# Moving the condition vectors of a two-block transformer out of the attention stages and into the feed-forward stage

**Profile.** The page is one execution under the profiler, slowest core; times in us unless marked ns, Lnnn a source line. Parts: engine busy times, 40 slices in busy tenths (PEclk is TensorE's granted clock), DMA queues, the critical chain, the costliest instruction groups (busy, mean ns, idle before and its releaser), DMA issues.

```text
span 1716.5 us, 24774 instructions
## 1 busy us (share of the span) xinstructions
PE 1375.1 (80%) x10737; PEld 857.7 (50%) x10737; DVE 655.6 (38%) x1116; ACT 163.1 (10%) x413; POOL 5.0 (0%) x10
## 2 busy tenths in 40 slices
PE   6898998676667756675776667667999999999997
PEld 4797854222212212221222122215777999999997
DVE  2647553501100101110011001106547777877775
ACT  2013320100000000000000000001422000120001
POOL 1000000000000000000000000000000000000000
PEclk8998999988888878878888888889999999999999
DMA  9989959999999999999999999997953654524541
GB/s 402 365 329 420 424 209 400 405 431 431 432 431 431 431 431 432 431 431 431 431 432 431 431 431 431 432 430 303 414 245 122 234 197 170 217 89 160 208 181 64
DMA packets 46847, 590.16 MB, mean 344 GB/s; under 512 B 5392, under 2 KB 7856, under 8 KB 9664
## 3 DMA queue, kind: packets, MB, share of 16 engines
q1 hardware_dynamic: 43184, 583.89, 81.7%
q10 hardware_dynamic: 3600, 5.34, 1.0%
HBM read 586.58 MB, written 2.62 MB: 343 GB/s over the span
## 4 chain that ended last, share of the span: by engine, by line
DMA 50%; PE 44%; DVE 4%; ACT 1%; issue 1%; SPq 0%; DVEq 0%; ACTq 0%
DMA ring<-in_w 45%; PE ps L2064 5%; PE ps L2059 4%; PE ps L2060 4%; PE ps L1574 4%; PE ps L1865 3%; PE ps L1753 3%; PE ps L1512 3%; PE ps L1886 3%; PE ps L2075 2%; PE ps L2074 2%; PE ps L2073 2%; DMA ring<-in_w_in 2%; DMA ring<-in_w_ada 2%; DVE ring_parts L823 1%
## 5 line engine op out<-in xcount | busy, mean ns | idle before, releaser
L1865 PE MATMUL ps<-ring,mixT 128*32 128x512 f32 x2016 | 297.3, 725 | 164.7 <-DMA ring<-in_w 163.7
L1886 PE MATMUL ps<-ring,arena 128*32 128x512 f32 x1024 | 171.9, 807 | 108.2 <-DMA ring<-in_w 98.1
L1865 PEld LDWEIGHTS ps<-ring,mixT 128*32 128x32 f32 x2016 | 61.6, 121 | 374.1 <-issue 192.5
L1199 DVE TENSOR_TENSOR arena<-arena,ps 128x512 f32<-128x512 f32 x16 | 11.0, 687 | 487.9 <-PE ps L1865 487.9
L823 DVE TENSOR_TENSOR ring_parts<-ring,ring_parts 128x1024 fp32r<-128x1024 f32 (+3 forms) x119 | 189.7, 1625 | 1.1
L2059 PE MATMUL ps<-mixT_parts,ring_parts 128*128 128x256 f32 x704 | 169.5, 281 | 0.6 <-issue 0.6
L2060 PE MATMUL ps<-mixT_parts,ring_parts 128*128 128x256 f32 x704 | 169.5, 281 | 0.0
L1886 PEld LDWEIGHTS ps<-ring,arena 128*32 128x32 f32 x1024 | 33.0, 130 | 230.0 <-DMA ring<-in_w 147.1
L820 DVE CAST ring_parts<-ring 128x1024 fp32r<-128x1024 f32 (+3 forms) x119 | 100.4, 890 | 122.4 <-DMA ring<-in_f 72.8
L2059 PEld LDWEIGHTS ps<-mixT_parts,ring_parts 128*128 128x128 f32 x704 | 133.2, 189 | 2.1 <-issue 1.4
L2060 PEld LDWEIGHTS ps<-mixT_parts,ring_parts 128*128 128x128 f32 x704 | 132.8, 189 | 0.8
(11 more groups left out here) (380 smaller groups left out, 1389.7 us busy)
## 6 DMA issues: line engine op xcount, KB each, us to landing
ring<-in_w SPq DMA_DIRECT2D x190, 2048.0 KB, 25.8
ring<-in_ada_w SPq DMA_DIRECT2D x24, 2048.0 KB, 13.5
ring<-in_f SPq DMA_DIRECT2D x22, 2048.0 KB, 7.8
ring<-in_w_ada SPq DMA_DIRECT2D x12, 2048.0 KB, 14.4
ring<-in_f SPq DMA_DIRECT2D x22, 1024.0 KB, 6.7
ring<-in_w_in SPq DMA_DIRECT2D x5, 2048.0 KB, 18.2
ring<-in_w_out SPq DMA_DIRECT2D x2, 2048.0 KB, 13.3
ring<-in_mix_in SPq DMA_DIRECT2D x2, 2048.0 KB, 21.1
```

The source lines that it names most:

```text
L1865: last = mm(ps[rows[u], j, :], XeT[:, 2 * m + k, rows[u]], w[:, u, k * FE:(k + 1) * FE], start=(m == 0 and k == 0), stop=(m == 3 and k == 1))
L1886: last = mm(ps[rows[u], m, :], heT[:, k, rows[u]], w[:, u, m * 512:(m + 1) * 512], start=(k == 0), stop=(k == FE // P - 1))
```

**Starting point.**

| what | value |
| --- | --- |
| median of 3 runs | 1718.15 us (1711.32 to 1720.84) |
| profiled execution | 1718.55 us, span 1716.5 us |
| granted TensorE clock, mean | 0.902 |
| busy: TensorE, VectorE, ScalarE | 80%, 38%, 10% of the span |
| chain that ended last | DMA 50%, PE 44%, DVE 4%, ACT 1% |
| ScalarE activation of 128x512 (L665) | 597 ns mean |
| DMA, 150 to 200 us (front attention) | 425 GB/s |
| DMA, 1220 to 1240 us (second attention) | 428 GB/s |
| DMA, 1360 to 1500 us (feed-forward, layer 0) | 195 GB/s |

**Computes.**

```python
x = first_block(x, c, w_ada, b_ada, ...)        # attention + conv, then 64 experts
x = second_block(x, c_2, ctx_2, c_ctx_2, ada_w_2, ada_b_2, ...)

def ada_mod(cond, w, b):                        # condition vectors
    m = jax.nn.silu(cond) @ w + b               # [1024] @ [1024, 6144]
    return jnp.split(m[..., None, :], 6, axis=-1)

def second_block(...):
    for layer in range(2):
        sh1, sc1, g1, sh2, sc2, g2 = ada_mod(c, ada_w[layer], ada_b[layer])
        if layer == 0:
            csh1, csc1, *_ = ada_mod(c_ctx, ada_w[0], ada_b[0])
            xcn = rms_norm_2(ctx, g0) * (1 + csc1) + csh1
        xn = rms_norm_2(h, g[layer]) * (1 + sc1) + sh1
        y = even_mixer(xn, xcn, ...) if layer == 0 else pool_mix(xn, ...)
        h = h + g1 * y
        hn = rms_norm_2(h, gf[layer]) * (1 + sc2) + sh2
        h = h + g2 * ((silu(hn @ w1) * (hn @ w3)) @ w2)     # hidden width 2816
    return rms_norm_2(h, final_g)
```

**Modification.** The second block's layer 1 condition vectors (12 of the 24 chunks) are no longer ring chunks. Their weights are transposed on the host (`adaT`) and loaded in halves of 1 MB during the feed-forward steps; VectorE multiplies each half, block by block, with the condition laid along the free axis (`crow`) and sums it (`accum_out`), which leaves the vectors as columns. The 12 chunks of layer 0 are now 4 in the front, together ahead of the first pair, and 8 in the second attention. The high parts of the feed-forward weights are made by ScalarE instead of VectorE. Gates of layer 1 are spread from the columns by TensorE (`gate_columns`).

```diff
-RO = RL0 + 12
+RO = RL0 + 4
-RMO = RL1 + 12
+RMO = RL1 + 8
+        halves = (modrow[:, 0:2048], ctx_in.rearrange("p t d -> p (t d)"))
+        crow = modrow[:, 2048:3072]
+        acc = modcol[:, 0:2, :].rearrange("p l c -> p (l c)")
 # SyncE
-            for c in range(12):
+            for c in range(4):
                 load(RL0 + c, A["ada_w_2"][c], CHUNK)
-            for c in range(1, 12):
-                load(RL1 + c, A["ada_w_2"][12 + c], CHUNK)
+            for c in range(1, 8):
+                load(RL1 + c, A["ada_w_2"][4 + c], CHUNK)
+            def ada_load(d, i=None):
+                for h in range(2):
+                    if d:
+                        before = 2 * (d - 1) + h + 1
+                        sp.wait_ge(ad_used, before if i is None else i * 4 + before)
+                    else:
+                        sp.wait_ge(*((side_used, 2), (b_T, 8))[h])
+                    src = (A["adaT"][d, h] if i is None else
+                           A["adaT"][bass.ds(i * 2 + d, 1), h].rearrange("d p n -> p (d n)"))
+                    sp.dma_start(halves[h], src).then_inc(ad_in[h], 16)
             def ffn_step(l, c, i=None):
...
                 sp.dma_start(w2[s], part(A["f2"])).then_inc(w2_in[s], 16)
+                if l == 0:
+                    ada_load(c, i)
+                elif c == 2:
+                    ada_load(NF)
 # ScalarE
+            def high_pieces(out, v, n, arrived, signal):
+                act.wait_ge(*arrived)
+                for a in range(n):
+                    cols = slice(a * 1024, (a + 1) * 1024)
+                    nc.scalar.activation(out[:, cols].bitcast(F32R), v[:, cols], ACT.Copy).then_inc(signal, 1)
+            def ffn_step(l, c, i=None, more=True):
+                g = NF * l + c
+                s, at = (g + 1) % 2, 16 * ((g + 1) // 2 + 1)
+                at = at if i is None else i * 16 + at
                 for f in range(2):
+                    if more and f == 0:
+                        high_pieces(w13H[s], w13[s], 4, (w13_in[s], at), w13_high)
+                    elif more:
+                        high_pieces(w2H[s], w2[s], 2, (w2_in[s], at), w2_high)
 # VectorE
+            def ada_blocks(d, i, blocks, into):
+                for b in blocks:
+                    h, at = b // 2, 16 * (d + 1)
+                    if b % 2 == 0:
+                        dve.wait_ge(ad_in[h], at if i is None else i * 32 + at)
+                    v = piece(halves[h], b % 2)
+                    last = stt(v, v, 1.0, crow, ALU.mult, ALU.mult,
+                               accum_out=acc[:, into + b:into + b + 1])
+                    if b % 2:
+                        last.then_inc(ad_used, 1)
             def ffn_step(l, c, i=None, more=True):
                 g = NF * l + c
+                ada = c < NF - 1 and (l == 0 or c in (0, NF - 2)) 
+                if ada:
+                    ada_blocks(d, i, (0, 1), into)
                 if more:
-                    split13(g + 1, i, (0, 1))
+                    low13(g + 1, i, (0, 1))
+                if ada:
+                    ada_blocks(d, i, (2,), into)
                 hidden(g, 0, i)
                 if more:
-                    split13(g + 1, i, (2, 3))
-                    split2_high(g + 1, i)
+                    low13(g + 1, i, (2, 3))
+                if ada:
+                    ada_blocks(d, i, (3,), into)
                 hidden(g, 1, i)
                 if more:
-                    split2_low(g + 1)
+                    low2(g + 1, i)
 # TensorE
+            def gate_columns(n, c0, b0):
+                pe.wait_ge(ad_cols, n)
+                for k in range(KD):
+                    last = mm(ps[:, b0 + k // 4, (k % 4) * P:(k % 4 + 1) * P], acc[:, c0 + k:c0 + k + 1].to_broadcast([P, P]),
+                              ident, start=True, stop=True)
+                last.then_inc(g_mm, 1)
-            ada(0)
-            ada(1)
+            for n in range(4):
+                ada(n)
...
-            for u, (a, b, c) in enumerate((((2,), (), (3,)), ((4,), (5,), (6,)), ((7,), (8,), (9,)), ((10,), (11,), ()))):
+            for u in range(PAIRS):
...
             gap = {0: (lambda: ada(2), lambda: spectrum(2)), 1: (lambda: ada(3), lambda: spectrum(3)),
-                   2: (lambda: ada(4), lambda: ada(5)), 3: (lambda: mixed(0), lambda: ada(6)),
-                   4: (lambda: ada(7), lambda: mixed(1)), 5: (lambda: ada(8), lambda: (ada(9), mixed(2))),
-                   6: (lambda: ada(10), lambda: mixed(3)), 7: (lambda: ada(11), lambda: None)}
+                   2: (lambda: ada(4), nothing), 3: (lambda: mixed(0), nothing), 4: (lambda: ada(5), lambda: mixed(1)),
+                   5: (lambda: mixed(2), nothing), 6: (lambda: ada(6), lambda: mixed(3)), 7: (lambda: ada(7), nothing)}
```

More of the change, by code:

```diff
@@ L69 @@
 for _n, _w in [("cosn", 512), ("sinn", 512), ("cosd", 128), ("nsind", 128), ("pool", 2048), ("rcos", 64),
-               ("rsin", 64), ("wmask", 512)]:
+               ("rsin", 64), ("wmask", 512), ("ada1", 48)]:
     CONB[_n] = (_at, _at + _w)
@@ L327, in build @@
             sem, ["f_h", "f_s", "f_g", "f_out", "h_split", "w_low", "w13_split", "w2_split"])
+        ad_in = [sem(f"ad_in{n}") for n in range(2)]
+        ad_used, ad_cols, w13_high, w2_high = map(sem, ["ad_used", "ad_cols", "w13_high", "w2_high"])
         w13_in, w2_in = ([sem(f"{n}_in{s}") for s in range(2)] for n in ("w13", "w2"))
@@ L444, in _ @@
             load(RM + 1, *span(A["mix_in"], MIX_CUTS[1], MIX_CUTS[2]))
-            load(RM + 3, A["ada_w_2"][12], CHUNK)
+            load(RM + 3, A["ada_w_2"][4], CHUNK)
             load(RM + 4, *span(A["mix_in"], MIX_CUTS[0], MIX_CUTS[1]))
@@ L629, in _ @@
             nc.scalar.activation(sd24[:, 0:16], SS[:, 0:16], ACT.Sqrt, scale=1.0 / HD, bias=epsc).then_inc(head_sd, 1)
[L630 to L633, removed]
             act.dma_start(sinkB, A["sink"].partition_broadcast(P)).then_inc(misc_in, 16)
@@ L676, in _ @@
             act.wait_ge(side_used, 2)
-            act.dma_start(modrow[0:P:32, 3072:4608], A["adab"][2]).then_inc(bias2_in, 16)
+            act.dma_start(modrow[0:P:32, 3072:4608], A["adab"][1]).then_inc(bias2_in, 16)
+            act.wait_ge(cx_tr, 3)
+            nc.scalar.activation(crow, ps[:, 2:4, :].rearrange("p b n -> p (b n)"), ACT.Copy).then_inc(cx_T, 1)
             with act.Fori(0, E // QD - 1) as i:
@@ L769, in gate @@
                 nc.scalar.activation(gB[:, :], flat(b0, b0 + 2), ACT.Copy).then_inc(g_ev, 1)
-            def ffn_step(l, c, i=None):
-                for f in range(2):
-                    n = 2 * (NF * l + c) + f + 1
+            def high_pieces(out, v, n, arrived, signal):
[7 more added lines that the diff above has]
+                at = at if i is None else i * 16 + at
+                for f in range(2):
+                    if more and f == 0:
+                        high_pieces(w13H[s], w13[s], 4, (w13_in[s], at), w13_high)
+                    elif more:
+                        high_pieces(w2H[s], w2[s], 2, (w2_in[s], at), w2_high)
+                    n = 2 * g + f + 1
                     b = (n - 1) % 4
@@ L779, in ffn @@
                 ffn_step(l, 0)
-                with act.Fori(0, (NF - 1) // 2) as i:
+                rounds = (NF - 1) // 2 - l
+                with act.Fori(0, rounds) as i:
                     for c in (1, 2):
                         ffn_step(l, c, i)
+                for c in range(2 * rounds + 1, NF):
+                    ffn_step(l, c, None, c < NF - 1)
+                    if c == NF - 2:
+                        gate(6, 0)
             gate(3, 2)
@@ L801, in _ @@
             act.dma_start(rowB, A["final_g"].partition_broadcast(P)).then_inc(row_in, 16)
-            gate(6, 2)
             norm_out(4, 4)
@@ L868, in columns @@
                 v = ps[:, bank:bank + (b - a) // 4, :].rearrange("p b (c n) -> p (b c) n", n=P)
-                last = nc.vector.tensor_copy(modcol[:, l, 4 * a:4 * b].rearrange("p (c j) -> p c j", j=4), v[:, :, 0:P:32])
+                last = nc.vector.tensor_copy(modcol[:, min(l, 1), 4 * a:4 * b].rearrange("p (c j) -> p c j", j=4), v[:, :, 0:P:32])
                 if l == 1:
@@ L1041, in combined, with ada_first @@
                 tt(attn5[:, :, :, u, :], Ot[:, :, 0], Ot[:, :, 2], ALU.add).then_inc(a_done, 1)
[L1043 to L1053, removed]
+            def ada_first():
+                done(dve, RL0 + 3)
+                m = modrow[:, 1536:2048]
+                tt(m, ps[:, 0, :], m, ALU.add).then_inc(ada_ev, 1)
             dve.wait_ge(bias2_in, 32)
+            ada_first()
             logits(0)
@@ L1062, in _ @@
             probabilities(1)
-            ada_half(0)
             logits(2)
@@ L1069, in _ @@
             probabilities(3)
-            ada_half(1)
             combined(3)
             columns(0, 4, 8, 0, 2)
-            columns(1, 0, 8, 2, 3)
+            columns(1, 0, 4, 2, 3)
             dve.wait_ge(a_done, PAIRS)
@@ L1376, in combined2, with ada_later @@
```

(135 more changed lines are left out.)

**Predicted.** It took TensorE to bind the front attention and a loop through SyncE's weight load to bind first feed-forward steps. Savings of 10.5 us against about 22 us lost gave about +11 us: 1729 us, between 1704 and 1748.

**After the run.** Run time went up by 2.2%.

The changed kernel takes 1754.67 us (median of 4 runs, 1753.78 to 1757.66); the kernel before took 1717.64 us in the same comparison. The ratio is 1.0223, with a 95% interval of 1.0192 to 1.0255: 37 us slower.

A forecast was written before the change was run, and what follows sets the result against it.

The forecast's parts named there:

- the loop in the feed-forward stage: First feed-forward stage: weight load held behind a condition half makes steps some 19.5 us, 3 us longer; about 22 us lost.
- the front attention: Front attention: pairs without chunks save some 6.5 us, less 3.7 us for two chunks now ahead; 3 us saved.
- the nine times 3 us of the forecast: First feed-forward stage: nine steps, each 3 us longer through the loop, less the first slack, give about 22 us.
- 5 us of slack taken off: First feed-forward stage: the first slack, subtracted from the nine longer steps to give about 22 us.
- the two further chunks: Front attention: two chunks now standing ahead of the first pair cost 3.7 us.
- the forecast of the softmax chain: Front attention: transposes still wait 2.98 us for the softmax, so a pair shrinks from 14.5 us only to about 12.3.
- less DMA in the front gives nothing by itself: Front attention: 16 MB less from DMA saves nothing, since the ring fills up and waits for the attention.
- Two small savings: Second attention: four chunks of 1.96 us go, 5 us saved; pool stage: gate rows leave, 2.5 us saved.

**Why the prediction was right in its direction and wrong in its size.**

The forecast was 1729 us, between 1704 and 1748; the kernel took 1754.67 us. Slower was right. Two terms of its sum were off by 7 us each, the loop in the feed-forward stage (22 us, measured 29.2) and the front attention (3 us saved, measured 4.0 lost).

**The main cause was named, and is shown.** It is a loop through SyncE's queue in the first feed-forward stage, worth about 27 of the 37 us. The prediction said that the weight load of the next step would stand behind a 1 MB half of the condition weights, that this half waits for VectorE's last condition block, and that this block stands behind the weights of the load before. With only the second half moved behind the weight load in SyncE's order, the kernel took 1727.78 us instead of 1754.67, and the stage 183.4 us instead of 212.7 (183.4 before the change). With all four blocks at the head of VectorE's step, which frees the half early, it took 1725.82 us, the stage 183.2 us. The loop's step was forecast at 19.5 us and took 19.2, where the step before took 16.76.

**Its size was 22 us in the forecast and 29.2 us in the trace.** The forecast left out the 2 MB for the pool stage, which SyncE issues once in this stretch. Before, it went out 11 us ahead of the next weight load; in the loop the queue is late, it goes out about 1 us ahead of one, and that load took 14.5 us instead of some 9.3: 5 us. The rest is in the other steps: the nine times 3 us of the forecast, 5 us of slack taken off, were in the trace seven steps 2.4 us longer each, one 3.7 us longer and the one with the pool load 7.6 us longer, which is 28.5 of the 29.2 us. No slack came off, so the nearness of the other 23 us to the forecast is in part luck. In the two runs that changed only the front attention the stage took 210.1 and 211.0 us, 27 and 28 us more than before, and the load beside the pool's took 12.8 us: the excess over the forecast is 5 to 7 us.

**The step that failed is the saving in the front attention.** The prediction took a pair without chunks at about 12.3 us, and 3 us gained in all: 6.5 us in the pairs, less 3.7 us for two further chunks ahead of them. It counted from a pair of 14.5 us; the three in the trace of the kernel before took 13.7, 14.6 and 14.0. The two further chunks cost more than their 3.7 us: from the first chunk to the first scores TensorE took 12.4 us instead of 6.6, with a pause of 2.2 us in the fourth chunk whose cause is open. The first pair took 12.05 us; then TensorE, which waited 4.86 us for the first softmax, had its granted clock at 0.50 to 0.92 between 155 and 165 us and at 0.55 on average from 180 to 215 us (0.92 before the change). The transposes took 0.90 us instead of 0.55, later pairs 13.2 and 16.1 us, and the experts began 4.0 us later, not 3 us earlier. With idle matmuls that only fill TensorE's waits, the clock stayed at 1.00 through the first three pairs, pairs took 11.2 to 12.8 us, the experts began 5.7 us earlier than before the change, and the kernel took 1743.65 us. Each of these trace figures is from one profiled execution, and the start of the pairs moves between executions: in the three other runs with the same front attention the experts began at 265.1, 269.7 and 269.8 us, against 262.6 before. Counted from the first scores, the way to the experts took 110.3 us before, 109.3 to 113.0 in the four runs with the changed front, and 101.7 with the waits filled: without the fill the 6.5 us were not there at all. So the forecast of the softmax chain was sound, and what it lacked is that the removed chunks had kept TensorE at its upper clock. The Trainium skill says in "TensorE: Matmul & The Clock Gate", "Part 1: The HAM clock gate", that an idle array falls to 1.2 GHz of 2.4; the granted 0.50 in these rows is that level.

**That less DMA in the front gives nothing by itself was right**: from 180 to 215 us the DMA moved nothing (427 GB/s before). By 152 us SyncE had issued six loads that are used only behind the attention, as many as the ring has slots, and its next transfer waits in the code for the last pair; it went out at 220.26.

**One cost was missed**: the row that VectorE multiplies by, the condition laid along the free axis, takes 16 matmul records and a ScalarE copy ahead of the second expert quad. The prediction had no term for it. It costs 3.2 us there, the loads behind it come later by as much, and the last expert load landed 3.1 us later, counted from the experts' start; in the run that left the row out this stretch is 3.5 us shorter.

**Two small savings were taken too large.** From the last expert load to the first feed-forward stage, with the second attention in it, 5 us were forecast and 0.9 found. In the six other runs of the changed kernel's code this stretch took 145.9 to 148.8 us, against 147.2 before, so no saving is shown. TensorE waited there for ScalarE in three places for 1.9 to 2.2 us, with clocks of 0.83 to 0.93 from 1250 to 1280 us. That the clock is the reason there too was not tested. From the pool stage to the end 2.5 us were forecast, and 0.5 us were lost: 0.9 gained, and 1.4 lost in the second feed-forward stage, whose cause is open.

In sum, against a forecast of 11.5 us: 7.2 us more in the loop, 7.0 in the front, 3.1 for the row, 4.1 and 3.0 in the small savings give 35.9 us, which is the difference of the two spans.

**What to carry to other kernels.**

When a new transfer joins an in-order queue, ask what its wait hangs on, and whether that hangs on a later entry of the same queue: here such a circle cost 27 to 29 us although VectorE and ScalarE had room for the new work (146 and 71 us busy in 180 once the loop was open), and moving one issue behind another gave it back. When small work is taken off TensorE in a stage that is bound by latency, price the stage also at the lower clock, since the removed work may have been what kept the upper one. One-off work put "somewhere in the stream" can cost most of its time at a place where the stream has no slack. The two repairs, the moved issue and the filled waits, were not run together.

**What the runs showed that had not been expected.**

TensorE's removed work was worth more than its own time: without it the front attention's part of the kernel was 4.0 us longer, with useless matmuls in its place 5.7 us shorter than before, a swing of 9.7 us for some 11 us of idle matmuls (8.3 to 12.9 us against each of the four runs without them). But the fill has to fit: with twice as much, the clock stayed at 1.00 and nothing was gained.

Moving the halves to ScalarE's queue let the weight load go out in time, and still brought back only 13.5 of the 27 us: the load then landed after 9.9 us instead of 7.7, and the halves after 10 to 12 us.
